# Gate and up products as seven block products, feed-forward tiles in chunks of 4, 6, 6 and 6

## The chip, the cores and the metric

The kernel runs on one core of one Trainium2 chip. The metric is the device time of one execution in microseconds (us). TensorE (PE in the rows) multiplies, VectorE (DVE) and ScalarE (ACT) work beside it, GpSimd (POOL) and SyncE (SP) mostly issue transfers.

## The reference, cut to what matters

Two layers of a transformer block follow each other, then one block of another kind that the change does not touch. Each of the two layers has two feed-forward networks (FFN 1 and FFN 2) around a mixing part, so there are four FFNs. With 512 tokens, a model width of 1024 and a hidden width of 2816:

```python
def rms_norm(x, g):
    y = xf * lax.rsqrt(jnp.mean(xf * xf, axis=-1, keepdims=True) + EPS)
    return (y * g.astype(jnp.float32)).astype(x.dtype)

def swiglu(h, w_gate, w_up, w_down):
    return (jax.nn.silu(h @ w_gate) * (h @ w_up)) @ w_down

for l in range(DEPTH):
    x = x + 0.5 * swiglu(rms_norm(x, ffn1_norm[l]), ffn1_w_gate[l], ffn1_w_up[l], ffn1_w_down[l])
    ...  # four mixers between w_in and w_out
    x = x + 0.5 * swiglu(rms_norm(x, ffn2_norm[l]), ffn2_w_gate[l], ffn2_w_up[l], ffn2_w_down[l])
    x = rms_norm(x, final_norm[l])
```

## The kernel before

The activations lie transposed: features on the 128 partitions, 8 feature tiles (k) by 512 tokens. Every fp32 operand is kept as two parts, a rounded high part (`w_hi`, `h_hi`, `hid_hi`) and the rest (`w_lo`, `h_lo`, `hid_lo`); a product is three matmuls for each k (high by high, high by low, low by high), all on L906 of `product`. ScalarE makes the high part with a copy (L1618 for weights, L1663 for the hidden tile), VectorE the low part with a subtraction (L2178, L2278).

An FFN has 22 hidden tiles of 128 rows. One tile is a gate product and an up product, 8 k each, 48 matmuls of 512 columns on one pair of PSUM banks (`gate_up`). The operand is x times its gain, and the normalising factor `rstd` of each token is multiplied in after the product, so the first tile starts before the factor is known. For each tile VectorE (`hidden`) scales the gate (L2271), ScalarE takes Silu (L1659), VectorE multiplies in up (L2273) and, behind a drain, `rstd` again (L2275), then it splits the weights of the tile after next (L2178) and makes the low part of the hidden tile (L2278). The tiles go in two halves of 11; behind each half come eight `down` products (d = 0 to 7, one for each feature tile of the output, 33 matmuls of 512 columns each), and VectorE adds half of each to x (L2317, L2338). Behind the second half of an FFN each new x tile also gets its next gain (`gained`, L2183), is split (`second_part`, L2189) and its square is summed (`add_square`, L2198, and in FFN 2 a second sum for the norm that follows the layer, `add_square_next`, L2208); PE goes on with the next stage as the tiles come ready. In FFN 1 of the second layer, VectorE still owes the final norm of the layer before, `norm_out` (L2247, eight instructions), behind the first tile. The norm factor comes to VectorE by a copy from PSUM behind a spread over the partitions (L894 on PE, L2239 and, in FFN 1 of the second layer, L2241 on VectorE).

Weights come in panels of 1 MB, the gate and the up block of a tile, into two slots of `raw`, used in turn; SP's `take` loads a slot when VectorE has split what was in it. Each engine runs its own queue in the written order and waits at semaphores (`wait_ge`); the engines' order around the change is written out by hand.

Of the kernel before, what the change touches and what calls it, by code (L numbers as in the profile page):

```python
# [14 lines left out]
P = 128  # L15
D = 1024
# [34 lines left out]
KH = KF // 2  # L51
N_HALF = KH + KD
N_FFN = 2 * N_HALF
# [13 lines left out]
assert KH % 2 and KD % 2 == 0  # L67
# [218 lines left out]
def build_program(nc, A, out):  # L286
    ctx = ExitStack()
    with ctx:
# [24 lines left out]
        hid_hi = sb("hid_hi", [P, KH, S], F32R, wide_at)  # L313
        hid_lo = sb("hid_lo", [P, KH, S], F32R, wide_at + 4 * KH * S)
# [3 lines left out]
        w_lo = sb("w_lo", [P, 2, PAN], F32R, work_at + 8 * PAN)  # L318
        raw = sb("raw", [P, 2, PAN])
        t5_bias = sb("t5_bias", [P, HEADS, T5_W])  # L320
        na_bias = sb("na_bias", [P, HEADS, NA_M * GRID_W])
        mixed = sb("mixed", [P, 2, T, G])
# [29 lines left out]
        junk = sb("junk", [P, G])  # L352
        gain_rope = sb("gain_rope", [P, 2, T, 2 * ROPE])
# [21 lines left out]
        silu, hid_full = probs, probsT  # L375
        x_gain = mix_rows[:, 0:2, :]
# [27 lines left out]
        bank = [banks[:, b * S:(b + 1) * S] for b in range(8)]  # L404

# [87 lines left out]
        hid_ready = sem("hid_ready")  # L493
        down_done = sem("down_done")
# [223 lines left out]
        def ffn_first(f, half):  # L718
            return (0 if f == 1 else PAN_FFN2) + half * N_HALF

        def hid_at(l, f, half):

            return at_layer(l, 2 * KF, (f - 1) * KF + half * KH)

        def down_at(l, f, half):
            return at_layer(l, 4 * KD, 2 * (f - 1) * KD + half * KD)
# [11 lines left out]
        def _(sp):  # L738
# [30 lines left out]
            def load_down(l, f, i, half, d, more=0):  # L769
                take(l, i, more)  # L770
                w = w_down[f][l].rearrange("(k p) n -> p k n", p=P)
                for a, b in ((0, KH // 2), (KH // 2, KH)):
                    sp.dma_start(raw[:, slot(l, i), a * P:b * P].rearrange("p (k n) -> p k n", k=b - a),
                                 w[:, half * KH + a:half * KH + b, bass.ds(d * P, P)]).then_inc(raw_loaded[slot(l, i)], 16)
# [14 lines left out]
            def load_ffn(l, f):  # L789
                for half in range(2):  # L790
                    first = ffn_first(f, half)
                    whole = l == 0 and f == 1 and half == 0
                    if whole:
                        load_gate_up(l, f, first, 0, whole=False)
                        load_gate_up(l, f, first + 1, 1)
                        sp.wait_ge(first_gate_loaded[1], 16)
                        sp.dma_start(na_mask[:, :], A["na_mask"]).then_inc(const_loaded, 16)
                        sp.dma_start(rope[:, :, :], A["rope"]).then_inc(const_loaded, 16)
                        sp.dma_start(t5_bias[:, :, :], A["t5_rel"]).then_inc(const_loaded, 16)
                    with sp.Fori(0, KH // 2 - whole) as i:  # L800
                        for c in range(2):
                            load_gate_up(l, f, first + c + 2 * whole, i * 2 + half * KH + c + 2 * whole, i)
                    load_gate_up(l, f, first + KH - 1, half * KH + KH - 1)
                    with sp.Fori(0, KD // 2) as i:
                        for c in range(2):
                            load_down(l, f, first + KH + c, half, i * 2 + c, i)
# [42 lines left out]
        def _(pool):  # L849
            pool.wait_ge(const_loaded, 16 * 3)  # L850
            for l in range(DEPTH):
                pool.wait_ge(x_ready, at_layer(l, 4, 1))
                pool.dma_start(cols[:, :], A["cols"][l]).then_inc(layer_loaded, 16)
                pool.dma_start(rows[:, :], A["rows"][l].partition_broadcast(P)).then_inc(layer_loaded, 16)
                pool.dma_start(na_bias[:, :, :], A["na_rel"][l]).then_inc(layer_loaded, 16)
                pool.wait_ge(layer_loaded, at_layer(l, 48, 48))
# [9 lines left out]
        def _(pe):  # L866
# [30 lines left out]
            def product(to, left, right, n, ready=None, hid=None, begin=True, end=True):  # L897


                for k in range(n):  # L900
                    if ready is not None:
                        pe.wait_ge(h_ready, ready + k + 1)
                    if hid is not None and k in (0, n - 1):
                        pe.wait_ge(hid_ready, hid - 1 if k == 0 else hid)
# [55 lines left out]
            def down(l, i, b, d, hid_count, more=0):  # L960

                split(l, i, more)
                pe.wait_ge(down_added, d + 1)
                product(bank[MIXED + b][:, :], w_parts(slot(l, i), KH, P, slice(None)),
                        [lambda k, x=x: x[:, k, :] for x in (hid_hi, hid_lo)], KH, hid=hid_count).then_inc(down_done, 1)

            def ffn(l, f):
                c = 0 if f == 1 else 2
                for half in range(2):
                    first, g = ffn_first(f, half), hid_at(l, f, half)  # L970
                    if half == 0:
                        n, q, next_ = ffn_norm(l, f)
                        if n == 0:
                            first_gate_up()
                        else:
                            gate_up(l, first, 0, g, ready=operand(l, c), between=lambda: sums_of_squares(n, next_))
                        spread_roots(q, next_ is not None)
                    with pe.Fori(0, KH // 2) as i:
                        for c in range(2):
                            j = c + 1 - half  # L980
                            gate_up(l, first + j, j % 2, g + i * 2 + j, i)
                    if half == 1:
                        gate_up(l, first + KH - 1, 0, g + KH - 1)
                    d = down_at(l, f, half)
                    with pe.Fori(0, KD // 2) as i:
                        for c in range(2):
                            down(l, first + KH + c, c, d + i * 2 + c, g + KH, i)
# [625 lines left out]
        def _(act):  # L1613
# [42 lines left out]
            def gate_up(l, g, b, at):  # L1656

                act.wait_ge(gate_scaled, g + 1)
                act.activation(silu[:, b, :], silu[:, b, :], ACT.Silu).then_inc(silu_ready, 1)  # L1659

            def hid_part(g, b, at):
                act.wait_ge(hid_whole, g + 1)
                act.copy(hid_hi_flat[:, at], hid_full[:, b, :]).then_inc(hid_hi_ready, 1)  # L1663

            hid_hi_flat = hid_hi[:, :, :].rearrange("p k s -> p (k s)")
# [8 lines left out]

            def ffn(l, f):
                for half in range(2):
                    first, g = ffn_first(f, half), hid_at(l, f, half)
                    if half == 0:
                        n, _, next_ = ffn_norm(l, f)
                        if n:  # L1680
                            norm_root(n, next_)

                    def tile(j, i, next_):

                        at = bass.ds(i * (2 * S) + j * S, S) if i is not None else slice(j * S, (j + 1) * S)
                        turn_ = 0 if i is None else i * 2
                        more = 0 if i is None else i
                        gate_up(l, g + turn_ + j, j % 2, at)
                        split(l, first + j + 2, next_, more)
                        hid_part(g + turn_ + j, j % 2, at)  # L1690

                    tile(0, None, PAN)
                    with act.Fori(0, (KH - 3) // 2) as i:
                        for j in (1, 2):
                            tile(j, i, PAN)
                    for j in (KH - 2, KH - 1):
                        tile(j, None, KH * P)
                    d = down_at(l, f, half)
                    if half == 0:
                        with act.Fori(0, KD // 2 - 1) as i:  # L1700
                            for c in range(2):
                                act.wait_ge(down_done, d + i * 2 + c + 1)
                                split(l, first + KH + c + 2, KH * P, i)
                        for c in range(2):
                            act.wait_ge(down_done, d + KD - 2 + c + 1)
# [1608 lines left out]
```

## Time and profile before

| what | value |
|---|---|
| median of three runs | 2427.04 us (2423.78 to 2427.71) |
| the profiled execution's own time, its span from the first to the last instruction | 2422.0 us |
| median above that span | 5.04 us |
| PE busy | 2388.1 us, 99% |
| VectorE busy | 1268.0 us, 52% |
| ScalarE busy | 923.1 us, 38% |

A busy PE is one with a matmul in flight; matmuls overlap, so the distance between starts tells what one costs, not its duration.

### The profile page before, as it was taken

Reading aid. Unit: us, or ns where it says so; the run is one execution under the profiler, and the core shown is the slowest. Engines: PE = TensorE matmul, PEld = TensorE weight load, DVE = VectorE, ACT = ScalarE, POOL = GpSimd, SP = SyncE. Lnnn points to the kernel's source line nnn. Section 1 sums busy time; section 2 is a strip of 40 time slices with the busy share of each in tenths; the row PEclk is TensorE's granted clock in tenths of the full one; section 3 lists DMA queues with packets and bytes.
Section 4 is the critical chain, followed back from the end, with each engine's and each line's share of the span. In section 5 each row is a group of like instructions: output and inputs, shape, how many; then the busy total and the mean of one; then the engine's idle time right before and its main releaser. Section 6 shows DMA issues by size and latency. Waiting matters only on the chain.

```text
span 2422.0 us, 35922 instructions
## 1 busy us (share of the span) xinstructions
PE 2388.1 (99%) x14420; PEld 1921.9 (79%) x14420; DVE 1268.0 (52%) x2017; ACT 923.1 (38%) x1425; POOL 28.5 (1%) x28
## 2 busy tenths in 40 slices
PE   8999999999999999999999999999999999999998
PEld 6888888856788888888888888667888888779687
DVE  5434454568664344574344445686543446583564
ACT  4222233477432222332122245774322224452623
POOL 2000000000000000020000000000000000000000
PEclk9999999999999999999999999999999999999999
DMA  7233333200233333343333332002333333322001
GB/s 229 81 99 106 88 94 98 81 1 19 70 87 93 98 102 86 106 122 93 100 102 84 106 98 64 19 2 72 102 87 95 104 88 118 96 87 70 2 4 70
DMA packets 322769, 201.43 MB, mean 83 GB/s; under 512 B 9888, under 2 KB 313984, under 8 KB 322272
## 3 DMA queue, kind: packets, MB, share of 16 engines
q1 hardware_dynamic: 322112, 195.68, 27.9%
q0 software_dynamic: 544, 4.18, 0.5%
q8 instruction: 78, 1.28, 0.2%
q14 instruction: 35, 0.29, 0.0%
HBM read 197.74 MB, written 2.10 MB: 83 GB/s over the span
## 4 chain that ended last, share of the span: by engine, by line
PE 93%; DVE 3%; ACT 2%; DVEq 1%; issue 0%; DMA 0%; ACTq 0%; SPq 0%
PE bank L906 74%; PE bank L1095 4%; PE bank L1126 2%; PE bank L1078 2%; PE bank L1139 2%; PE bank L1186 2%; PE bank L1431 1%; PE bank L1041 1%; PE bank L1053 0%; DVE top L2573 0%; DVE bank L2579 0%; DVEq L2558 0%; DVEq L2595 0%; PE bank L1051 0%; DVE spare_hi L2564 0%
## 5 line engine op out<-in xcount | busy, mean ns | idle before, releaser
L906 PE MATMUL bank<-h_hi,w_hi 128*128 128x512 f32 x1568 | 612.4, 391 | 0.3 <-DVE w_lo L2761 0.2
L906 PE MATMUL bank<-h_hi,w_lo 128*128 128x512 f32 x1568 | 610.1, 389 | 0.0
L906 PE MATMUL bank<-h_lo,w_hi 128*128 128x512 f32 x1568 | 610.1, 389 | 0.0
L2178 DVE TENSOR_TENSOR w_lo<-raw,w_hi 128x2048 fp32r<-128x2048 f32 (+2 forms) x197 | 407.5, 2069 | 163.4 <-ACT w_hi L1618 161.3
L1618 ACT CAST w_hi<-raw 128x2048 fp32r<-128x2048 f32 (+2 forms) x198 | 340.6, 1720 | 386.6 <-PE bank L906 344.9
L906 PEld LDWEIGHTS bank<-h_hi,w_hi 128*128 128x128 f32 x1568 | 294.3, 188 | 66.8 <-issue 5.0
L906 PEld LDWEIGHTS bank<-h_hi,w_lo 128*128 128x128 f32 x1568 | 294.3, 188 | 61.3
L906 PEld LDWEIGHTS bank<-h_lo,w_hi 128*128 128x128 f32 x1568 | 294.3, 188 | 60.7 <-issue 0.2
L1659 ACT ACTIVATE probs<-probs 128x512 f32<-128x512 f32 x88 | 55.6, 632 | 686.7 <-DVE probs L2271 686.7
L906 PE MATMUL bank<-hid_hi,w_hi 128*128 128x512 f32 x704 | 273.9, 389 | 0.0
L906 PE MATMUL bank<-hid_lo,w_hi 128*128 128x512 f32 x704 | 273.9, 389 | 0.0
L906 PE MATMUL bank<-hid_hi,w_lo 128*128 128x512 f32 x704 | 273.9, 389 | 0.0
L2271 DVE TENSOR_TENSOR probs<-bank,mixed 128x512 f32<-128x512 f32 x88 | 60.9, 692 | 406.2 <-PE bank L906 405.6
L906 PE MATMUL bank<-w_hi,h_hi 128*128 128x512 f32 (+2 forms) x448 | 159.8, 357 | 0.0
L906 PE MATMUL bank<-w_hi,h_lo 128*128 128x512 f32 (+2 forms) x448 | 158.4, 353 | 0.0
L906 PE MATMUL bank<-w_lo,h_hi 128*128 128x512 f32 (+2 forms) x448 | 158.3, 353 | 0.0
L906 PEld LDWEIGHTS bank<-hid_hi,w_hi 128*128 128x128 f32 x704 | 132.1, 188 | 27.5
L906 PEld LDWEIGHTS bank<-hid_hi,w_lo 128*128 128x128 f32 x704 | 132.1, 188 | 27.4
L906 PEld LDWEIGHTS bank<-hid_lo,w_hi 128*128 128x128 f32 x704 | 132.1, 188 | 27.4
L1126 PE MATMUL bank<-work 64*128 64x512 f32 (+2 forms) x320 | 103.5, 635 | 2.9 <-ACT probs L1852 2.9
L906 PEld LDWEIGHTS bank<-w_hi,h_hi 128*128 128x128 f32 x448 | 84.6, 189 | 10.6 <-issue 0.8
L906 PEld LDWEIGHTS bank<-w_hi,h_lo 128*128 128x128 f32 x448 | 84.6, 189 | 10.3
(436 smaller groups left out, 2642.7 us busy)
## 6 DMA issues: line engine op xcount, KB each, us to landing
raw<-in_ffn_w_up SPq DMA_DIRECT2D x88, 512.0 KB, 5.2
raw<-in_ffn_w_gate SPq DMA_DIRECT2D x87, 512.0 KB, 4.0
raw<-in_w_in SPq DMA_DIRECT2D x60, 512.0 KB, 4.5
raw<-in_ffn_w_down SPq DMA_DIRECT2D x64, 384.0 KB, 4.0
raw<-in_ffn_w_down SPq DMA_DIRECT2D x64, 320.0 KB, 3.4
raw<-in_w_out SPq DMA_DIRECT2D x24, 512.0 KB, 4.5
na_bias<-in_na_rel POOLq DMA_DIRECT2D x2, 1792.0 KB, 9.6
raw<-in_w_in SPq DMA_DIRECT2D x8, 416.0 KB, 3.7
```

Source lines behind the costliest of these rows:

```text
L906: last = pe.matmul(to, left[a](k), right[b](k), start=(begin and k == 0 and a + b == 0), stop=(end and k == n - 1 and a == 1))
L1041: last = pe.transpose(b[0:part.shape[1], j * P:(j + 1) * P], part, ident[:, :])
L1078: last = pe.matmul(to[half * HD:(half + 1) * HD], share[:, half * HD:(half + 1) * HD], value, start=begin, stop=end)
L1095: last = pe.matmul(bank[d % 4], w[:, k, cut], h[:, k, :], start=(begin and k == ks[0] and w is hi and h is h_hi), stop=(end and k == ks[-1 ...
L1126: pe.matmul(bank[SCORE + 2 * (p % 2) + j], q, k, start=True, stop=True).then_inc(scores_done, 1)
L1139: last = pe.transpose(bank[PAIR_TURNED + j][:, t * P:(t + 1) * P], pair_probs(p)[:, j, t * P:(t + 1) * P], ident[:, :])
L1186: last = pe.matmul(out2_bank(d), w[:, k, cut], h[:, k, :], start=begin and k == ks[0] and h is h_hi and w is hi, stop=end and k == ks[-1] ...
L1431: last = pe.matmul(to[rows_, unit_cut(z)], left(rows_, z, *unit), right(rows_, z, *unit), start=True, stop=True)
L1618: act.copy(w_hi[:, at, 0:n], raw[:, at, 0:n]).then_inc(hi_ready[at], 1)
L1659: act.activation(silu[:, b, :], silu[:, b, :], ACT.Silu).then_inc(silu_ready, 1)
L2178: dve.tensor_tensor(w_lo[:, at, 0:n], raw[:, at, 0:n], w_hi[:, at, 0:n].bitcast(F32), ALU.subtract)\
L2271: dve.tensor_tensor(silu[:, b, :], bank[2 * b][:, :], rstd, ALU.mult).then_inc(gate_scaled, 1)
```

## The change

Four tiles of each FFN stay as they are. The other 18 are computed from a normalised operand (x times gain times `rstd`) in three chunks of six. The gate and up weights of a tile are seen as a 2 by 2 block matrix (gate or up by the first or second four k), the operand as 2 by 2 (four k by 256 tokens), and the eight block products are replaced by seven with sums of blocks (Strassen's method in Winograd's form). Each is 4 k by 3 matmuls of 256 columns, 84 in a tile. VectorE makes the weight sums (`block_sums_of`) and the low parts (`block_second`), ScalarE the high parts (`block_first`); partial results are added up in PSUM, and ScalarE copies them between PSUM regions (`first_copy_of` and so on). The operand's sums are made once in each FFN (`normed_rows`, `mix_operands`) beside the four plain tiles. The down products go in four groups of eight, behind each chunk, of 12, 18, 18 and 18 matmuls, from panels of four (first chunk) or two d's. The table `t5_bias` now shares its memory with the sums, so GpSimd loads it in each layer, behind the last gate product of FFN 1, and `na_bias` waits for that product too. Loops are written out.

```diff
+PLAIN = 4
+CHUNKS = (PLAIN, 6, 6, 6)
+DOWN_W = [4 * P, 2 * P, 2 * P, 2 * P]
...
             for l in range(DEPTH):
                 pool.wait_ge(x_ready, at_layer(l, 4, 1))
...
+                pool.wait_ge(gate_up_done, hid_at(l, 1, KF))
                 pool.dma_start(na_bias[:, :, :], A["na_rel"][l]).then_inc(layer_loaded, 16)
+                pool.dma_start(t5_bias[:, :, :], A["t5_rel"]).then_inc(layer_loaded, 16)
```

PE's queue:

```diff
+            def down_all(l, f, c, begun=0):
+                n = CHUNKS[c]
+                down(l, f, c, 0, range(begun, n - 1))
+                down(l, f, c, 1, range(n - 1))
+                down(l, f, c, 0, [n - 1])
+                down(l, f, c, 1, [n - 1])
+                for d in range(2, KD):
+                    if d == KD - 1 and c < len(CHUNKS) - 1:
+                        tile_first(l, f, CHUNK_AT[c + 1])
+                    down(l, f, c, d, range(n))
...
+            def tile_second(l, f, j):
+                pe.wait_ge(part_split, split_at(l, f, j=j, part=1))
+                pe.wait_ge(sums_copied, copied_at(l, f, "first", j))
+                seven(l, f, j, gate_later(j), S2, N2).then_inc(products_done, 1)
...
+            def seven_tiles(l, f, c):
+                first, last = CHUNK_AT[c], CHUNK_AT[c] + CHUNKS[c] - 1
+                for j in range(first, last + 1):
+                    if j > first:
+                        tile_first(l, f, j)
+                        tile_up(l, f, j - 1)
+                        tile_last(l, f, j - 1)
+                    tile_second(l, f, j)
+                    tile_seventh(l, f, j)
+                    tile_gate(l, f, j)
+                    tile_third(l, f, j)
+                begun = 3
+                down(l, f, c, 0, range(begun))
+                tile_up(l, f, last)
+                tile_last(l, f, last)
+                down_all(l, f, c, begun)
```

ScalarE's queue, with the wait of the first two tiles of a chunk for the down products behind which their slot is free:

```diff
+            def block_first(l, f, j, part):
...
+                if j == CHUNK_AT[chunk_of(j)] or j - 1 == CHUNK_AT[chunk_of(j)]:
+                    c = chunk_of(j) - 1
+                    d = (KD // DOWN_PANELS[c]) * (DOWN_PANELS[c] - 1 + j - CHUNK_AT[c + 1]) - 1
+                    act.wait_ge(down_done, down_at(l, f, c, d) + 1)
...
+            def seven_tiles(l, f, c):
...
+                for j in range(first, last + 1):
+                    more = j < last
+                    if j > first:
+                        third_copy_of(l, f, j - 1)
+                    if more:
+                        block_first(l, f, j + 1, 0)
+                    first_copy_of(l, f, j)
+                    if more:
+                        block_first(l, f, j + 1, 1)
+                    if j > first:
+                        seven_silu(l, f, j - 1)
+                    if more:
+                        block_first(l, f, j + 1, 2)
+                    second_copy_of(l, f, j)
...
+                    if j > first:
+                        hid_first(l, f, j - 1)
+                    if more:
+                        block_first(l, f, j + 1, 3)
```

VectorE's queue:

```diff
+            def block_sums_of(l, f, j):
...
+                dve.drain()
+                dve.tensor_tensor(sums[:, 1, :], a11, a21, ALU.add)
+                dve.drain()
+                dve.tensor_tensor(a21, a21, a22, ALU.add)
+                dve.tensor_tensor(sums[:, 0, :], sums[:, 1, :], a22, ALU.add)
+                dve.drain()
+                dve.tensor_tensor(sums[:, 2, :], sums[:, 0, :], a12, ALU.add).then_inc(part_summed, 1)
...
+            def seven_tiles(l, f, c):
...
+                    if more:
+                        block_sums_of(l, f, j + 1)
+                    if j > first:
+                        seven_up(l, f, j - 1)
+                    if more:
+                        block_second(l, f, j + 1, 0)
+                    if j > first:
+                        seven_hid(l, f, j - 1)
+                    if more:
+                        block_second(l, f, j + 1, 1)
...
+                    if j > first:
+                        hid_second(l, f, j - 1)
+                    if more:
+                        block_second(l, f, j + 1, 2)
+                        block_second(l, f, j + 1, 3)
...
+                for j in range(PLAIN):
+                    plain_tile(l, f, j)
+                    if j == 0:
+                        normed_rows(l, f)
+                        if f == 1 and l:
+                            norm_out(l - 1)
+                    if j == 1:
+                        mix_operands()
+                    if j == 2:
+                        for b in (N1, T3, N2):
+                            operand_second(l, f, b, operand_part(b, True), mixes[:, b - N1], operand_part(b))\
+                                .then_inc(part_split, 1)
...
-                        if k + 2 < KD:
-                            split(l, first + KH + k + 2, KH * P)
+                    if k in (1, 3):
+                        split_down(l, f, c, k + 3)
...
-                        if k + 2 >= KD:
-                            after_ffn(l, f, k + 2 - KD)
+                    if k in (5, 7):
+                        after_ffn(l, f, (k - 5) // 2)
```

`block_first` and `block_second` work on parts 0, 1 and 2 of 1024 columns and part 3 of 512. PE needs part 0 of a tile for `tile_first`, part 1 for `tile_second` and part 3 for `tile_last`; `tile_third` needs part 2 and ScalarE's `second_copy_of`, `tile_up` its `third_copy_of` (two copies of 256 columns). `seven_up` is one VectorE sum of PSUM and SBUF (512 columns) behind `tile_up`, `seven_hid` multiplies in Silu, `hid_second` is the subtraction for the hidden tile. `mix_operands` is one instruction of 1024 columns and six of 512. The last lines are the end of an FFN: which splits of down panels and of the next stage's first two panels stand in it.

## Rows read from the trace of the kernel before

**Rows 1.** The page: busy time of PE; the chain that ended last, by engine.
```profile
PE 2388.1 (99%) x14420; PEld 1921.9 (79%) x14420; DVE 1268.0 (52%) x2017; ACT 923.1 (38%) x1425; POOL 28.5 (1%) x28
...
PE 93%; DVE 3%; ACT 2%; DVEq 1%; issue 0%; DMA 0%; ACTq 0%; SPq 0%
```

**Rows 2.** Timeline of VectorE, one tile: start us, duration us, line, shapes, idle before.
```profile
228.96 0.69 DVE L2271 TENSOR_TENSOR probs<-bank,mixed 128x512 f32<-128x512 f32 x1 [4.79 <-PE bank L906]
230.35 0.69 DVE L2273 TENSOR_TENSOR probsT<-probs,bank 128x512 f32<-128x512 f32 x1 [0.70 <-ACT probs L1659]
231.13 0.69 DVE L2275 TENSOR_TENSOR probsT<-probsT,mixed 128x512 f32<-128x512 f32 x1
232.15 2.29 DVE L2178 TENSOR_TENSOR w_lo<-raw,w_hi 128x2048 fp32r<-128x2048 f32 x1 [0.33 <-ACT w_hi L1618]
234.35 0.69 DVE L2278 TENSOR_TENSOR hid_lo<-probsT,hid_hi 128x512 f32 x1
239.84 0.69 DVE L2271 TENSOR_TENSOR probs<-bank,mixed 128x512 f32<-128x512 f32 x1 [4.79 <-PE bank L906]
```

**Rows 3.** Timeline of PE, matmuls of 256 columns: first and last of 159.
```profile
2187.03 0.28 PE L906 MATMUL bank<-w_hi,h_lo 128*128 128x256 f32 x1
...
2205.99 0.28 PE L906 MATMUL bank<-w_lo,h_hi 128*128 128x256 f32 x1
```

**Rows 4.** DMA issues: KB each, median us from issue to landing.
```profile
raw<-in_ffn_w_up SPq DMA_DIRECT2D x88, 512.0 KB, 5.2
...
na_bias<-in_na_rel POOLq DMA_DIRECT2D x2, 1792.0 KB, 9.6
```

**Rows 5.** Timeline of ScalarE in the tile of rows 2.
```profile
230.22 1.90 ACT L1618 CAST w_hi<-raw 128x2048 fp32r<-128x2048 f32 x1
232.02 0.61 ACT L1663 CAST hid_hi<-probsT 128x512 f32 x1
```

**Rows 6.** Groups by line and form, other sizes: count, busy us, mean ns.
```profile
L1618 ACT CAST w_hi<-raw 128x1408 fp32r<-128x1408 f32 x64 | 87.9, 1374 | 247.0 <-PE bank L906 247.0
...
L2073 ACT COPY work<-bank 128x256 f32<-128x256 f32 x8 | 3.2, 394 | 0.0
...
L2178 DVE TENSOR_TENSOR w_lo<-raw,w_hi 128x1408 fp32r<-128x1408 f32 x64 | 104.0, 1624 | 18.0 <-ACT w_hi L1618 15.9
```

**Rows 7.** Timeline of VectorE, the eight instructions of a whole x.
```profile
2197.57 5.39 DVE L2247 SCALAR_TENSOR_TENSOR xT<-xT,cols,mixed 128x512 f32<-128x512 f32 x8 [0.23 <-issue]
```

**Rows 8.** Timeline of PE and VectorE, FFN 1 of the second layer, start of its second tile.
```profile
1050.25 0.48 PE L906 MATMUL bank<-h_hi,w_hi 128*128 128x512 f32 x1
...
1051.89 0.69 DVE L2271 TENSOR_TENSOR probs<-bank,mixed 128x512 f32<-128x512 f32 x1
```

**Rows 9.** Timeline of VectorE, end of FFN 2, first layer: tile 6 of x.
```profile
1028.28 0.69 DVE L2338 SCALAR_TENSOR_TENSOR xT<-bank,xT 128x512 f32<-128x512 f32 x1 [2.27 <-PE bank L906]
...
1030.35 0.69 DVE L2189 TENSOR_TENSOR h_lo<-mixed,h_hi 128x512 fp32r<-128x512 f32 x1 [0.74 <-ACT h_hi L1636]
...
1031.93 0.69 DVE L2208 TENSOR_TENSOR mixed<-mixed,probsT 128x512 f32<-128x512 f32 x1
1033.30 2.29 DVE L2178 TENSOR_TENSOR w_lo<-raw,w_hi 128x2048 fp32r<-128x2048 f32 x1 [0.68 <-ACT w_hi L1618]
1035.75 0.69 DVE L2338 SCALAR_TENSOR_TENSOR xT<-bank,xT 128x512 f32<-128x512 f32 x1 [0.16 <-PE bank L906]
```

**Rows 10.** Timeline of PE there: last down matmul; sums of squares.
```profile
1035.33 0.39 PE L906 MATMUL bank<-hid_hi,w_lo 128*128 128x512 f32 x1
...
1041.26 0.95 PE L879 MATMUL bank<-ones,mixed 128*128 128x1 f32 x8
```

**Rows 11.** Timeline of VectorE, end of FFN 1, first layer: tile 6 of x.
```profile
368.36 0.69 DVE L2338 SCALAR_TENSOR_TENSOR xT<-bank,xT 128x512 f32<-128x512 f32 x1 [3.06 <-PE bank L906]
...
372.70 2.29 DVE L2178 TENSOR_TENSOR w_lo<-raw,w_hi 128x2048 fp32r<-128x2048 f32 x1 [0.86 <-ACT w_hi L1618]
```

**Rows 12.** Busy time and granted clock (PEclk) in the last 6 us.
```profile
2416.00:2422.00 6.00, 0.00 (x0) 0.00 (x0) 0.92 (x2) 0.67 (x2) 0.00 (x0) 0.79 0.86 341
```

More of the change, by code:

```diff
@@ L789, in load_ffn @@
             def load_ffn(l, f):
[L790 to L806, printed above, removed]
+                first = ffn_first(f)
+                for c, n in enumerate(CHUNKS):
+                    for j in range(CHUNK_AT[c], CHUNK_AT[c] + n):
+                        begin = l == 0 and f == 1
+                        load_gate_up(l, f, first + tile_panel(j), j, whole=not begin or j > 0)
+                        if begin and j == 1:
+                            sp.wait_ge(first_gate_loaded[1], 16)
+                            sp.dma_start(na_mask[:, :], A["na_mask"]).then_inc(const_loaded, 16)
+                            sp.dma_start(rope[:, :, :], A["rope"]).then_inc(const_loaded, 16)
+                    for d in range(0, KD, DOWN_W[c] // P):
+                        load_down(l, f, c, d)
             for l in range(DEPTH):
@@ L958, in first_gate_up, with down @@
                 pe.wait_ge(ones_ready, 1)
[L960 to L965, printed above, removed]
+            def down(l, f, c, d, ks):
+                n, w = CHUNKS[c], DOWN_W[c]
+                i = ffn_first(f) + down_panel(c, d)
+                to = bank[down_bank(c, d)]
+                if 0 in ks:
+                    split(l, i)
+                    before = [down_at(l, f, c_, d_) for c_ in range(c + 1) for d_ in range(KD)
+                              if down_bank(c_, d_) == down_bank(c, d) and (c_, d_) < (c, d)]
+                    if before:
+                        pe.wait_ge(down_added, before[-1] + 1)
+                hi, lo = w_parts(slot(l, i), n, w, slice(d * P % w, d * P % w + P))
+                for k in ks:
+                    if d < 2:
+                        pe.wait_ge(hid_ready, hid_at(l, f, CHUNK_AT[c] + k) + 1)
+                    pe.matmul(to, hi(k), hid_hi[:, k, :], start=(k == 0), stop=False)
+                    pe.matmul(to, hi(k), hid_lo[:, k, :], start=False, stop=False)
+                    last = pe.matmul(to, lo(k), hid_hi[:, k, :], start=False, stop=(k == n - 1))
+                if n - 1 in ks:
+                    last.then_inc(down_done, 1)
@@ L967, in ffn @@
             def ffn(l, f):
                 c = 0 if f == 1 else 2
[L969 to L987, printed above, removed]
+                first = ffn_first(f)
@@ new lines, in ffn @@
+                n, q, next_ = ffn_norm(l, f)
+                if n == 0:
+                    first_gate_up()
+                else:
+                    gate_up(l, first, 0, hid_at(l, f, 0), ready=operand(l, c), between=lambda: sums_of_squares(n, next_))
+                spread_roots(q, next_ is not None)
+                for j in range(1, PLAIN):
+                    gate_up(l, first + tile_panel(j), j % 2, hid_at(l, f, j))
+                down_all(l, f, 0)
+                pe.wait_ge(down_added, down_at(l, f, 0, 4) + 1)
@@ L989, in project @@
+                for c in range(1, len(CHUNKS)):
+                    seven_tiles(l, f, c)
             def project(l):
@@ new lines, in ffn @@
+                late_second(l, f, B11)
+                late_second(l, f, T4)
+                for d in range(2):
+                    down_add(l, f, 0, d)
+                for j in range(2):
+                    ks = slice(HALF_K + 2 * j, HALF_K + 2 * j + 2)
+                    last = operand_second(l, f, B21 + j, h_lo[:, ks, :], late_rows[j][:, :, :], h_hi[:, ks, :])
+                last.then_inc(part_split, 1)
+                for d in (2, 3):
+                    down_add(l, f, 0, d)
+                block_sums_of(l, f, PLAIN)
```

500 lines of the change are left out of this document (366 added, 134 removed).

## The prediction, made before the change was run

> **What bounds the kernel now.** I read the page first: PE is busy for 99% of the span and stands on 93% of the chain that ended last; VectorE and ScalarE have half or more of their time free [rows 1]. So a gain must come out of what PE streams, and a loss out of places where PE comes to wait. Second, the timeline of one feed-forward tile. VectorE takes up a tile every 239.84 − 228.96 = 10.88 us [rows 2]; that is PE's pace, 48 matmuls at 10.88/48 = 0.2267 us with no gap. Third, a stretch where matmuls of 256 columns follow each other: 158 steps in 18.96 us, 0.1200 us each [rows 3]. Read as a line, that is (0.2267 − 0.1200)/256 = 0.417 ns a column and 13.3 ns for each matmul whatever its width. Half the columns thus cost 53% of the time. Last, the stage boundaries, since the change makes four of them in an FFN where there were two.
>
> The sum is made on the profiled span, 2422.0 us; the median of the runs is 5.0 above it, and I carry that over. About 0.2% (4.9 us) is what a measurement of this kernel tells from no change.
>
> **Products.** A tile takes 84 × 0.1200 = 10.08 us in place of 10.88. 18 tiles in 4 FFNs: 72 × 0.80 = **57.6 us saved**. The down products are the same 528 matmuls an FFN, only ordered otherwise.
>
> A page speaks of the same step: the Trainium skill, "TensorE: Matmul & The Clock Gate", section on the back-to-back issue gap, gives columns over 2.4 GHz plus 2.5 ns. By it the tile would go from 10.36 to 9.17 us, and 72 tiles would save 86 us. The trace has 11 ns more for each matmul at both widths, and the measured steps stand in the sum.
>
> **VectorE and ScalarE inside a chunk.** Prices first. On VectorE, 512 columns take 0.69 us; the next independent instruction starts 0.09 before the end, one behind a drain 0.09 after it [rows 2]. So 512 columns occupy 0.60, or 0.78 before a drain; 1024 columns, between 0.69 and the 1.62 of 1408 [rows 6], are 1.22 (occupying 1.13), and 1536 are 1.76. ScalarE: 1.05 for 1024 columns, 1.47 for 1536, between 0.61 and 1.37 [rows 5, 6]; a PSUM copy of 256, 0.39 by the nearest row, which writes to SBUF [rows 6]. A copy within PSUM is not in the trace; I bound it by 0.3 and 0.7. A tile on VectorE: the four sums with drains 2.9, three low parts of 1024 columns 3.4, four instructions of 512 at 0.6 to 0.75, one short drain: 9.0 us of 10.08. ScalarE has some 6.0 us.
>
> Order matters as much as the sum. Count from PE's start of `tile_first(j)`. VectorE's sums for tile j+1 are done at 2.4; `seven_up(j-1)` waits for PE's second product, 3.1; low part 0 ends at 4.9; PE's third product ends at 4.32, Silu at 5.15, `seven_hid` at 5.95, part 1 at 7.1, `hid_second` 7.7, parts 2 and 3 at 9.4. That is 0.7 before the next tile starts, so VectorE holds the pace. Queued behind its wait for Silu are three low parts; PE asks for the earliest of them only in the next tile. On ScalarE `first_copy_of` ends at 2.2 where PE asks at 4.32, `second_copy_of` at 6.4 where PE asks at 8.64. No stall: 0. If VectorE needed over 0.7 us more, PE would pay the excess in each of 60 tiles. Weights: still 1 MB a tile; a slot is free at 9.4, the transfer lands in 5.2 [rows 4], and the sums need it 9 us later: 0.
>
> **Entry of a chunk.** PE's order is `tile_first` of the new tile, down product 7, `tile_second`. ScalarE's is `block_first` of the next tile, part 0, then `first_copy_of`, for which `tile_second` waits. That `block_first` waits for down product 7, so the copy queued behind it cannot be early. From the end of product 7 (t = 0): seen by ScalarE at 0.2, rounding until 1.25, copy 1.16 to 1.56, PE goes on at 1.7. Meanwhile VectorE adds product 7 until 0.9 and makes the sums until 3.85; ScalarE rounds parts 1 and 2 until 5.9, and only behind them `second_copy_of` until 6.2; PE asked for it at 1.7 + 3 × 1.44 = 6.0 and waits 0.3 more. 2.0 us a chunk, 12 chunks: **24.5 us lost**. Ends: without the second wait 20, with copies of 0.7 us 31.
>
> **Plain tiles.** VectorE's own work for a tile is 6.08 us, Silu start to the end of `hid_lo` [rows 2]. New beside it: `normed_rows`, eight instructions, 5.4 [rows 7]; `mix_operands`, 5.4; three low parts, 3.5. Count from PE's start of tile 1; VectorE begins tile 0 at 1.04 (1.64 where two copies precede it [rows 8], 0.6 less with one). It ends tile 0 and the rows at 12.4, tile 1 at 18.6, the mixing at 23.95, tile 2 and the low parts at 33.3; PE ended tile 3 at 32.72. Its last `hid_lo` comes at 39.4. PE has only 18 down matmuls that do without it, until 36.8 (before, there were 30): it waits 2.7 us. In FFN 1 of the second layer `norm_out` adds another 5.4 in the same place, so VectorE begins tile 1 at 18.9: the split for tile 3, done 5.5 into a tile [rows 2], is ready at 24.4 where PE asks at 21.84, that for the down panel 0.4 late, and the last `hid_lo` at 45.9 against 39.85. 2.6 + 0.4 + 6.1 = 9.1. Together 3 × 2.7 + 9.1 = **17.2 us lost**. Ends: 6 if half of the new work fits into gaps, 27 if it takes 2.5 us more in each FFN.
>
> **End of an FFN.** A down product of the last group takes 18 × 0.2267 = 4.08 us where it took 7.48. VectorE's work for an x tile in FFN 2 stays: 4.25 without a split, 7.3 with one of 2048 columns [rows 9], 5.3 with one of 1536 (it fills the 0.74 of waiting and adds the rest). From product 0: tiles 1 to 7 start at 3.2, 8.5, 12.75, 18.05, 22.3, 29.6 and 33.85, the last square is added at 38.2. PE is through its products at 25.15, gets the next stage's first panel at 29.6, and its sums of squares wait until 38.2; before, they began 5.7 us behind the last product [rows 10], which would be 30.85. 7.4 us, twice: 14.8. In FFN 1 there is no second sum: 3.5 and 6.6 [rows 11], tile 5 ends at 25.3: 0.2, twice. **15.2 us lost.** Ends: 8 and 18.
>
> **At nothing.** Behind a chunk's last tile PE has 21 down matmuls (4.8 us) beside Silu, `seven_hid`, one split of a down panel on ScalarE and `hid_lo` (3.5 us). GpSimd's new wait holds back `na_bias`, its mask sums and the table; attention waits for them, but the input projection, some 480 matmuls at about 0.2 us, lies between; uncovered it is twice two transfers of 9.6 us [rows 4]. SP's queue loses the table at the start and gets no later wait.
>
> **Sum.** 57.6 − 24.5 − 17.2 − 15.2 = 0.7 us gained: 2421.3 on the span, **2426.3** on the median.
>
> **The rivals.**
> *Boundaries cheaper.* VectorE's backlog in plain tiles and at the end does not reach PE as I laid it out: at the lower ends 6 and 8 in place of 17.2 and 15.2, and 20 at the entries, the gain is 57.6 − 34 = 23.6, 2403; half of the way is 2415. For it: VectorE is idle for 4.79 us of a tile now [rows 2]. Against it: the new work stands ahead of the tile in a written order.
> *Slower: VectorE sets the pace of the block tiles.* Place: `block_sums_of` to part 3, 9.0 us of work and 0.7 us of slack. From 0.7 us more in a tile on it decides; at 0.4 us beyond that, 60 × 0.4 = 24 us, 2450. For it: eleven instructions, four drains and a wait for ScalarE ahead of most of them; against it: each price is a row.
> *The clock.* In the last 6 us, with no matmul, the granted clock is 0.79 of full speed [rows 12], a mean over the 2.4 and the 1.2 GHz level; until then, PE is busy for 99% of the span [rows 1]. The change makes three idle stretches of 4.5 to 6 us. If the low level then held for as long as the idle, 15 us of work would lose half its pace: 7.5 us, 2434. The Trainium skill, the same page, section on HAM oscillation, warns of loops that let PE idle, since the clock is halved behind it; no run here shows it in mid-kernel.
> *Weight change hidden.* If the 13.3 ns vanished in the new products, 84 × 0.1067 = 8.96 a tile, 81 us more gained, 2345. That is nearly the page's rule above; the measured step of 0.1200 speaks against it [rows 3].
>
> **How the numbers follow.** Forecast, the gain eaten at the boundaries, 2420 to 2432: 0.44, of which 0.07 falls under 2422.2 and 0.06 over 2431.9. Cheaper boundaries 0.27, VectorE's pace 0.18, the clock 0.09 (0.03 of it within 0.2%), weight change 0.02. Faster 0.07 + 0.27 + 0.02 = 0.36; same 0.31 + 0.03 = 0.34; slower 0.06 + 0.18 + 0.06 = 0.30. Range: the forecast and the clock whole, three quarters of the cheaper case and two fifths of VectorE's: 0.44 + 0.09 + 0.20 + 0.07 = 0.80, 2408 to 2442.
>
> **What would show it.** Right: 256-column steps of 0.120 us and 10.1 us between block tiles; twelve pairs of waits of PE, 1.7 us for a ScalarE copy behind down product 7 and 0.3 for the next; 2.7 us (6 in FFN 1 of the second layer) for `hid_lo` in the down products of the first group; some 4.5 us for the split behind each FFN 2. Wrong: tiles over 10.3 us apart with PE waiting for VectorE, entries without a wait, or a granted clock below 1 behind them.

## The result, and the profile after

The changed kernel takes 2443.5 us (median of 7 runs, 2440.0 to 2454.5) where the kernel before takes 2427.0; the medians are 16.5 us apart. The ratio is 1.0055, with a 95% interval of 1.0034 to 1.0076, so the changed kernel is slower. The forecast was 2426.3, its range ended at 2442. The profiled executions differ by 16.7 us (2438.7 against 2422.0 of span), so the trace can be read for the cause. Some executions of either kernel (by their mean clock one of seven of the changed kernel's, eight of twelve in the second experiment) run some 35 us of the last 100 at half the granted clock and come out about 12 us longer; none of the readings below comes from there, but the profiled spans of the third and fifth experiment hold it.

The page of the changed kernel: busy time and instructions, then the chain that ended last.

```profile
PE 2355.1 (97%) x17012; PEld 2009.1 (82%) x17012; DVE 1654.7 (68%) x2594; ACT 1151.4 (47%) x1949; POOL 30.9 (1%) x30
...
PE 77%; DVE 13%; ACT 5%; DVEq 3%; issue 1%; DMA 0%; ACTq 0%; SPq 0%
```

TensorE is busy for 33 us less than before [rows 1], and still the span is longer: the chain now leaves it for VectorE and ScalarE for a fifth of the span. TensorE's waits, grouped, say where (total, number, longest):

```profile
PE bank L1139 <- ACT bank L1923: 18.0, 12, 1.5
PE bank L1047 <- DVE w_lo L2468: 17.9, 5, 4.0
PE bank L1116 <- DVE hid_lo L2559: 11.0, 4, 4.2
...
PE bank L1139 <- DVE more_lo L2643: 2.2, 12, 0.2
```

None of the four is in the kernel before. In the timeline of TensorE each is found where the prediction looked for it, but for one:

```profile
68.83 0.50 PE L1116 MATMUL bank<-hid_hi,w_hi 128*128 128x512 f32 x1 [2.37 <-DVE hid_lo L2559]
89.76 0.35 PE L1139 MATMUL bank<-ops_hi,more_hi 128*128 128x256 f32 x1 [1.50 <-ACT bank L1923]
94.49 0.36 PE L1139 MATMUL bank<-ops_hi,w_hi 128*128 128x256 f32 x1 [0.19 <-DVE more_lo L2643]
...
376.57 0.50 PE L1047 MATMUL bank<-w_hi,h_hi 128*128 128x512 f32 x1 [3.81 <-DVE w_lo L2468]
...
1038.69 0.50 PE L1047 MATMUL bank<-h_hi,w_hi 128*128 128x512 f32 x1 [3.95 <-DVE w_lo L2468]
```

These are a plain tile's hidden rows, the two waits at a chunk's entry, the end of FFN 1 and the end of FFN 2. The end of FFN 1, where the prediction had 0.2 us [rows 11], waits 3.81 us, and 3.85 in the second layer. VectorE and GpSimd at that place:

```profile
355.30 0.97 DVE L2473 TENSOR_SCALAR mixed<-xT,cols 128x512 f32<-128x512 f32 x1
...
359.33 0.68 DVE L2694 SCALAR_TENSOR_TENSOR xT<-bank,xT 128x512 f32<-128x512 f32 x1
...
360.62 2.71 DVE L2468 TENSOR_TENSOR w_lo<-raw,w_hi 128x1536 fp32r<-128x1536 f32 x1
363.26 1.63 DVE L2479 TENSOR_TENSOR h_lo<-mixed,h_hi 128x512 fp32r<-128x512 f32 x1
364.98 1.47 DVE L2488 TENSOR_TENSOR mixed<-mixed,probs 128x512 f32<-128x512 f32 x1
366.37 0.68 DVE L2694 SCALAR_TENSOR_TENSOR xT<-bank,xT 128x512 f32<-128x512 f32 x1
```
```profile
354.83 12.64 POOL L1003 TENSOR_TENSOR na_bias<-na_bias,na_mask 128x448 f32<-128x448 f32 x8 [11.08 <-DMA t_bias<-in_t_rel]
```

While GpSimd adds the mask, operations with both inputs in SBUF that take 0.69 us for 512 elements elsewhere take up to 1.6 (three of the four take 1.47 to 1.63, one 0.82), and 1536 elements take 2.71 in place of 1.75; only the additions that read a PSUM bank keep their 0.68 us. The new wait of GpSimd on the last gate and up tile put the eight additions exactly here.

The granted clock, in stretches of 2 us behind the wait at 376.57 (busy time of each engine, then the clock, the DMA share and GB/s):

```profile
376.00:378.00 2.00, 1.43 (x5) 1.19 (x6) 1.60 (x3) 0.21 (x1) 0.00 (x0) 0.90 0.27 24
378.00:380.00 2.00, 2.00 (x6) 1.58 (x5) 1.47 (x3) 0.94 (x2) 0.00 (x0) 0.50 0.90 308
380.00:382.00 2.00, 2.00 (x8) 1.55 (x8) 1.17 (x3) 0.81 (x2) 0.00 (x0) 0.75 0.50 193
382.00:384.00 2.00, 2.00 (x11) 1.64 (x10) 1.23 (x2) 2.00 (x2) 0.00 (x0) 1.00 0.00 0
```

TensorE runs at 1.2 GHz for about 3 us after it stood idle: 6 matmuls in 2 us in place of 11 a little later. The same follows the other three ends of an FFN and the waits at 729, 1080 and 1101 us, but not those at 69 and 1764 us.

### The profile page after: what moved, and what is told of

The parts are those of the page before. It is cut to its first block, busy times and chain, and to the rows that moved or that the text cites. A ratio compares the mean times of both kernels' runs of the same rounds, so it can differ in the third digit from the quotient of the medians.

```text
span 2438.7 us, 41315 instructions
## 1 busy us (share of the span) xinstructions
PE 2355.1 (97%) x17012; PEld 2009.1 (82%) x17012; DVE 1654.7 (68%) x2594; ACT 1151.4 (47%) x1949; POOL 30.9 (1%) x30
## 4 chain that ended last, share of the span: by engine, by line
PE 77%; DVE 13%; ACT 5%; DVEq 3%; issue 1%; DMA 0%; ACTq 0%; SPq 0%
PE bank L1047 16%; PE bank L1139 9%; PE bank L1141 9%; PE bank L1140 9%; PE bank L1116 5%; PE bank L1117 5%; PE bank L1118 5%; PE bank L1315 4%; DVE w_lo L2468 3%; PE bank L1346 2%; PE bank L1298 2%; PE bank L1359 2%; ACT w_hi L1838 2%; PE bank L1406 2%; PE bank L1651 1%
## 5 line engine op out<-in xcount | busy, mean ns | idle before, releaser
L2468 DVE TENSOR_TENSOR w_lo<-raw,w_hi 128x2048 fp32r<-128x2048 f32 (+2 forms) x117 | 241.5, 2064 | 153.6 <-ACT w_hi L1838 153.5
L1140 PE MATMUL bank<-h_lo,w_hi 128*128 128x256 f32 x864 | 244.5, 283 | 0.0
L1141 PE MATMUL bank<-h_hi,w_lo 128*128 128x256 f32 x864 | 244.5, 283 | 0.0
L1139 PE MATMUL bank<-h_hi,w_hi 128*128 128x256 f32 x864 | 244.4, 283 | 0.0
L1139 PE MATMUL bank<-ops_hi,more_hi 128*128 128x256 f32 x576 | 163.8, 284 | 18.0 <-ACT bank L1923 18.0
L2647 DVE TENSOR_TENSOR w_lo<-raw,w_hi 128x1024 fp32r<-128x1024 f32 x144 | 175.4, 1218 | 3.2 <-ACT w_hi L1911 3.2
L1047 PE MATMUL bank<-h_hi,w_hi 128*128 128x512 f32 x416 | 166.7, 401 | 10.7 <-DVE w_lo L2468 10.3
L1047 PE MATMUL bank<-h_lo,w_hi 128*128 128x512 f32 x416 | 164.4, 395 | 0.0
L1047 PE MATMUL bank<-h_hi,w_lo 128*128 128x512 f32 x416 | 164.1, 394 | 0.0
L1141 PE MATMUL bank<-ops_hi,more_lo 128*128 128x256 f32 x576 | 162.9, 283 | 0.0
```

Source lines behind the costliest of these rows:

```text
L1047: last = pe.matmul(to, left[a](k), right[b](k), start=(begin and k == 0 and a + b == 0), stop=(end and k == n - 1 and a == 1))
L1139: pe.matmul(columns_at(to), w_hi_[:, k, :], x_hi[:, k, :], start=(begin and k == 0), stop=False, skip_group_check=True)
L1140: pe.matmul(columns_at(to), w_hi_[:, k, :], x_lo[:, k, :], start=False, stop=False, skip_group_check=True)
L1141: last = pe.matmul(columns_at(to), w_lo_[:, k, :], x_hi[:, k, :], start=False, stop=(k == HALF_K - 1), skip_group_check=True)
L2468: dve.tensor_tensor(w_lo[:, at, 0:n], raw[:, at, 0:n], w_hi[:, at, 0:n].bitcast(F32), ALU.subtract)\
L2647: dve.tensor_tensor(w_lo[:, at, cut], raw[:, at, cut], w_hi[:, at, cut].bitcast(F32), ALU.subtract)\
```

## The experiments

All are compared with runs of the kernel before on the same chip; against those the changed kernel stands at 1.0055. What an edit gives is read from the span of its profile, the ratio or the median.

**Mask additions later.** GpSimd waits for the end of FFN 1 ahead of them:

```diff
                 pool.wait_ge(layer_loaded, at_layer(l, 64, 64))
+                pool.wait_ge(x_ready, at_layer(l, 4, 2))
```

> One edit to the changed kernel (2443.5 us): GpSimd's eight mask additions, which ran beside the last down products of FFN 1, wait for the end of that FFN and so run beside the input projection. Theory: they slow VectorE down there (its 1536-element subtraction took 2.71 us beside them and 1.76 us without). Then TensorE's wait at the end of each FFN 1 falls from 3.8 us to under 0.5, the granted clock behind it stays at 1, and with about 1.7 us of lost clock each the time is 2432 to 2434 us. Rival A: VectorE's backlog there comes from the new order of panels, as behind FFN 2: the wait stays at 3.5 to 4 us, 2442 to 2445. Rival B: the additions slow VectorE in the projection as much: the end of FFN 1 is mended, but the time comes back before the first scores, over 2440.

Measured 2429.2 us, ratio 1.0003 (0.9979 to 1.0026); the span fell by 12.0 us to 2426.7. The same operations of VectorE, then GpSimd's, then TensorE's step from the last down product (L1119) to the projection (L1048):

```profile
360.13 1.75 DVE L2469 TENSOR_TENSOR w_lo<-raw,w_hi 128x1536 fp32r<-128x1536 f32 x1
361.80 0.68 DVE L2480 TENSOR_TENSOR h_lo<-mixed,h_hi 128x512 fp32r<-128x512 f32 x1
362.58 0.69 DVE L2489 TENSOR_TENSOR mixed<-mixed,probs 128x512 f32<-128x512 f32 x1
```
```profile
383.38 10.99 POOL L1004 TENSOR_TENSOR na_bias<-na_bias,na_mask 128x448 f32<-128x448 f32 x8 [38.60 <-DVEq L2775]
```
```profile
373.39 0.39 PE L1119 MATMUL bank<-hid_hi,w_lo 128*128 128x512 f32 x1
373.62 0.39 PE L1048 MATMUL bank<-w_hi,h_hi 128*128 128x512 f32 x1
```

The durations are back, the wait is gone, and from the first projection matmul to the first scores it takes 114.70 us, as before (114.71), so the additions cost nothing there. VectorE has little beside them at that place, and its one subtraction of 2048 elements takes 2.36 us where 2.29 is usual. Both rivals fall. This one line is worth 12 to 14 of the 16.5 us (12.0 between the spans, 14.3 between the medians).

**ScalarE's order at a chunk's entry.**

```diff
+                    if j == first:
+                        first_copy_of(l, f, j)
+                        block_first(l, f, j + 1, 0)
+                        second_copy_of(l, f, j)
+                        for part in (1, 2, 3):
+                            block_first(l, f, j + 1, part)
+                        continue
```

> One edit to the changed kernel (2443.5 us): at the first tile of each chunk ScalarE does the two copies of the running sums ahead of the parts of the next tile's weights that it now does before them. Theory: the 1.5 us and 0.2 us waits at each of 12 entries (2.2 us a chunk over its matmuls' own pace) are ScalarE's order alone: both are gone, 12 x 1.7 to 2.0 = 20 to 24 us, 2419 to 2424 us. Rival: VectorE's three sums of the next tile begin only behind its addition of down product 7 and take most of 5.8 us; with the first wait gone the second tile's first product waits for them, 0.5 to 1.5 us at each entry, and half or less of the gain is left: 2430 to 2440.

The span fell by 21.2 us to 2417.5, inside the forecast; ratio 0.9966 (0.9943 to 0.999). The median of the runs, 2426.9 us (2415.8 to 2429.7), lies above the forecast. Of the four waits the two of a chunk's entry, the first and the last, are no longer in the list; TensorE's largest in the FFNs are

```profile
PE bank L1047 <- DVE w_lo L2475: 18.0, 5, 4.1
PE bank L1116 <- DVE hid_lo L2566: 11.1, 4, 4.3
```

and no new one appears: VectorE has the next tile's first part split at 94.3 us, 5.0 us behind the entry, and TensorE wants it 5.8 us behind. The rival falls, with 0.8 us to spare.

**Hidden rows before the second down panel**, on ScalarE and on VectorE alike:

```diff
-                else:
-                    split_down(l, f, 0, 4 * (j + 2 - PLAIN))
+                elif j + 1 < PLAIN:
+                    split_down(l, f, 0, 0)
                 hid_second(l, f, j)
+                if j + 1 == PLAIN:
+                    split_down(l, f, 0, 4)
```

> One edit to the changed kernel (2443.5 us): behind the fourth plain tile of each FFN, ScalarE and VectorE split the tile's hidden rows before the second down panel, not after it. Theory: the wait for hid_lo at the first down products (2.4, 2.2, 4.2 and 2.2 us) shrinks by a panel's two halves, about 2 us each, and the half clock behind the wait at 730 us goes with it: 8 to 11 us, 2432 to 2436 us. Rival: the second panel is then late by as much at the fifth down product, or the wait was for the hidden product itself: 2441 to 2445.

Ratio 1.001 (0.9987 to 1.0033), median 2435.3: 8 us, as the theory had it. The waits for `hid_lo` fall from 11.0 to 3.7 us in four, and the half clock at 730 us is gone. The largest that is left is 2.41 us in the second layer's FFN 1.

```profile
PE bank L1116 <- DVE hid_lo L2561: 3.7, 4, 2.4
```

**TensorE kept busy at the ends of the FFNs.**

```diff
+                for _ in range(15):
+                    pe.matmul(bank[4][:, :], hid_hi[:, 0, 0:P], hid_hi[:, 1, :], start=True, stop=True)
```

> One edit to the changed kernel (2443.5 us): at the end of each FFN TensorE does 15 products of 512 columns into a bank that nobody reads (3.4 us at full clock), in the time in which it waits for the next panel's split (3.8 to 4.0 us). No other engine's work changes and the wait ends when it did. Theory: the granted clock fell to 0.5 behind these waits because TensorE stood idle, and each drop cost about 1.7 us: the clock stays at 1 at all four places and the time is 2435 to 2438 us. Rival: the drops have another cause or cost nothing that counts: clock 0.5 behind the places as before, or 2442 to 2446 us.

Measured 2442.2 us, ratio 1.0045 (1.0025 to 1.0065): a gain of 1 us, where 5 to 8 was expected. At the ends of FFN 1 the theory holds: the clock stays up behind them,

```profile
376.00:378.00 2.00, 1.53 (x7) 1.05 (x6) 1.80 (x3) 0.02 (x1) 0.00 (x0) 1.00 0.19 16
378.00:380.00 2.00, 2.00 (x10) 1.64 (x9) 1.27 (x2) 1.14 (x2) 0.00 (x0) 1.00 0.87 279
```

and from the projection's first matmul to the scores it takes 114.84 us in place of 116.46, in the second layer 114.86 in place of 116.51: a drop costs 1.6 us. Behind FFN 2 it fails: the faster TensorE then waits for VectorE's last `h_lo`, 1.86 us in place of 0.24,

```profile
1042.68 0.50 PE L1047 MATMUL bank<-h_hi,w_hi 128*128 128x512 f32 x1 [1.86 <-DVE h_lo L2481]
```

and the clock falls behind that wait. In the changed kernel the drop ran while VectorE was late anyway, and here it comes after, where nothing hides it. From the entry of the last chunk to the next wait for a weight split (1079.91 us in the changed kernel, 1080.14 here) it takes 140.71 us in place of 137.52, and at the second layer's FFN 2 the loss is again 3.2 us (170.22 in place of 167.06 to the next wait behind it). So the filling gives back 3.3 us at two places and loses 6.4 at the other two; the small gain that remains comes with half clocks at 729 and 1590 us that this execution does not have, 1.5 us each.

**One operation less at the end of FFN 2.** For FFN 2 alone, ScalarE takes the row from xT with the gain as scale, and VectorE subtracts in one step:

```diff
-                    else:
-                        gained(h, k, x_gain[:, k % 2, :], col("final_norm", k), first_gain[:, k:k + 1])
...
+                    else:
+                        dve.wait_ge(h_hi_ready, h + k + 1)
+                        dve.scalar_tensor_tensor(h_lo[:, k, :], xT[:, k, :], tail_gains[:, k:k + 1],
+                                                 h_hi[:, k, :].bitcast(F32), ALU.mult, ALU.subtract).then_inc(h_ready, 1)
```

> One edit to the changed kernel (2443.5 us): behind the down products of FFN 2, VectorE no longer makes the scaled row (0.55 us) for ScalarE to split; ScalarE takes it from xT with the gain as its scale, and VectorE makes the low half from xT in one operation with the gain. This takes about 0.8 us from VectorE for each of 8 products. Theory: the 3.95 us wait behind FFN 2 is VectorE's backlog (its addition of product 6 came 8 us after the product); without it the wait is under 1 us at both places, no half clock follows, and the time is 2430 to 2435 us. Rival: the last rows' low halves are what sets the first gate product's end, and they come no earlier; the wait only moves behind the first matmul: 2440 to 2444.

Median 2436.4, ratio 1.0027 (1.0 to 1.0054): about 7 us by the medians, a little less than expected, and the interval overlaps that of the changed kernel. The waits behind the two ends of FFN 2 shrink and don't vanish; behind the first they are

```profile
1038.86 0.51 PE L1048 MATMUL bank<-h_hi,w_hi 128*128 128x512 f32 x1 [1.60 <-DVE w_lo L2474]
1044.88 0.50 PE L1048 MATMUL bank<-h_hi,w_hi 128*128 128x512 f32 x1 [0.93 <-DVE h_lo L2777]
```

So it is VectorE's backlog; the edit takes the two waits of one place from 4.19 to 2.53 us, the half clock behind them goes too, and the rest of the backlog stays. Part of the rival holds: the second wait, for the last low halves, grows from 0.24 to 0.93 us.

**The four together.** The edits are the first, second, third and fifth.

> The four edits together: mask additions behind the end of FFN 1, ScalarE's copies first at a chunk's entry, hidden rows split before the second down panel, and the one operation at the end of FFN 2. Theory: the waits lie behind one another on TensorE, so the gains add: 12 + 21 + 8 + 10 = 51 us from 2443.5, so 2390 to 2396 us, below the kernel before by 1.2 to 1.5%. Rival: with TensorE 2 us earlier in each chunk VectorE no longer keeps up (9.0 of 10.1 us in a tile), and the ends of the FFNs stall again: 2405 to 2415.

Measured 2393.0 us (2387.8 to 2401.3), ratio 0.984 (0.9805 to 0.9875): the gains add, and the version is faster than both kernels, 1.6% than the one before. TensorE's largest waits in the FFNs:

```profile
PE bank L1049 <- DVE w_lo L2484: 5.6, 3, 2.4
PE bank L1118 <- DVE hid_lo L2575: 4.0, 4, 2.8
...
PE bank L1049 <- DVE h_lo L2789: 1.9, 2, 1.0
```

**The output norm later, too.**

```diff
                         normed_rows(l, f)
-                        if f == 1 and l:
-                            norm_out(l - 1)
+                    if j + 1 == PLAIN and f == 1 and l:
+                        norm_out(l - 1)
```

> As the run before it, and the output norm of the first layer (eight operations of 0.69 us on VectorE) moves from behind the first plain tile of the second layer's FFN 1 to behind the fourth. Theory: the waits of 2.4 us for a panel's low half and of about 2 us for the hidden rows that were left in that FFN go: 4 to 5 us below the run before it, 2386 to 2391. Rival: the additions to the residual then come late for the banks of down products 4 to 7, and the time is the same or up to 3 us above it.

Measured 2392.1 us, no different from the run before it. The rival held: in that FFN the wait of 2.4 us for a panel's low half is gone and that of 2.8 us for the hidden rows became 1.20, but one of 4.76 us came up for a bank that VectorE's late addition frees. From the last wait behind the first layer's FFN 2 to the second layer's scores the profiles have 467.56 us in place of 469.28, 1.7 us that the spread of the runs hides.

```profile
1066.56 0.50 PE L1118 MATMUL bank<-hid_hi,w_hi 128*128 128x512 f32 x1 [1.20 <-DVE hid_lo L2575]
1078.41 0.76 PE L1118 MATMUL bank<-hid_hi,w_hi 128*128 128x512 f32 x1 [4.76 <-DVE xT L2712]
```

**The mask additions at the end of FFN 1 in the kernel before.**

```diff
                 pool.wait_ge(layer_loaded, at_layer(l, 48, 48))
+                pool.wait_ge(down_done, down_at(l, 1, 1) + KD - 2)
```

> One edit to the kernel before (2427 us): GpSimd's eight mask additions wait until six of the last eight down products of FFN 1 are done. Theory: they slow VectorE beside them in this kernel too (1.62 us to about 2.5 for a panel's low half, 0.69 to 1.2 to 1.6 for 512 elements), but VectorE has 3.06 us to spare at each product here, so TensorE waits at most 1 to 2 us more at each FFN 1: 2427 to 2431 us. Rival: VectorE's longer operations in the changed kernel came from its own traffic, not from GpSimd: durations as before.

Measured 2429.9 us, ratio 1.0004 (0.9976 to 1.0032). VectorE beside the additions:

```profile
362.62 0.69 DVE L2339 SCALAR_TENSOR_TENSOR xT<-bank,xT 128x512 f32<-128x512 f32 x1 [3.06 <-PE bank L907]
...
364.10 2.58 DVE L2179 TENSOR_TENSOR w_lo<-raw,w_hi 128x1408 fp32r<-128x1408 f32 x1
366.60 1.64 DVE L2190 TENSOR_TENSOR h_lo<-mixed,h_hi 128x512 fp32r<-128x512 f32 x1
368.32 1.47 DVE L2199 TENSOR_TENSOR mixed<-mixed,probs 128x512 f32<-128x512 f32 x1
370.10 0.69 DVE L2339 SCALAR_TENSOR_TENSOR xT<-bank,xT 128x512 f32<-128x512 f32 x1 [0.31 <-PE bank L907]
```

The same lengthening without any of the change, and it costs next to nothing: from the first up product to the first scores it takes 470.0 us where the kernel before takes 469.7. The idle time of 3.06 us at each down product, which the change had used up, takes it (0.31 is left). The rival falls.

## Why the prediction was wrong

**The products** came out as predicted. A chunk's own matmuls (504 of 256 columns at 0.1200 us and 144 of 512 at 0.2267) make 93.12 us, and the measured chunk from 89.76 to 185.08 us is 95.32.

**VectorE within a chunk** keeps up, as predicted: TensorE has no wait inside a chunk but those at its entry. The rival in which VectorE sets the pace of the block tiles, which would have ended near this time, is refuted: the time is right for another reason.

**The entry of a chunk** was right, cause and size: 95.32 less 93.12 is 2.2 us, 26.4 over 12, where 24.5 stood, and the second experiment took 21 of them away.

**The plain tiles** were right in place and nearly in size: 13.3 us of waits where 17.2 stood. But three of these waits are followed by a half clock, at about 1.5 us each: from the wait at 729.32 to the entry at 751.77 it takes 22.45 us, and in the fourth experiment, without the drop, 20.94 (727.87 to 748.81). With it the term is 17.8.

**The end of FFN 2** was right in cause, VectorE's backlog, and below the 7.4 us: from one FFN's sums of squares to the next's it takes 364.49 us in place of 362.04. This is 2.4 longer where 1.8 stood, and with the other terms at their measured sizes it leaves about 6.4 us for each end. The half clock behind the wait runs while VectorE is late anyway; the fourth experiment took it away alone and lost by it.

**The step that failed** is the one costed "at nothing": GpSimd's new wait. The prediction asked who waits for the mask sums and found the input projection ahead of that. It didn't ask what the sums run beside. They were moved from the second tile of FFN 1, where VectorE has time to spare, to the last down products, where the change had filled VectorE. So the end of FFN 1, put at 0.2 us, takes 4.0 us of wait (4.20 from start to start where 0.23 is usual) and 1.6 to 1.7 of half clock behind it, 11.3 us over two layers; the first experiment gives back 12.0. The price stood in the trace of the kernel before, at 41.75 and 44.52 us, in rows that were passed over:

```profile
41.75 2.84 DVE L2178 TENSOR_TENSOR w_lo<-raw,w_hi 128x2048 fp32r<-128x2048 f32 x1 [0.33 <-ACT w_hi L1618]
44.52 1.64 DVE L2278 TENSOR_TENSOR hid_lo<-probsT,hid_hi 128x512 f32 x1
```
```profile
39.62 12.00 POOL L860 TENSOR_TENSOR na_bias<-na_bias,na_mask 128x448 f32<-128x448 f32 x8 [9.19 <-DMA na_bias<-in_na_rel]
```

These take 2.29 and 0.69 us without GpSimd.

**The clock**, a rival at 0.09 and 7.5 us, was given too small a chance: two ends of FFN 1 and three plain waits make some 8 us. That this is near the price is partly luck, since it was worked out for the two ends of FFN 2, where the fourth experiment got nothing back for the drop, and for one plain wait. It wasn't an alternative to the other losses but came on top of waits of 2 to 4 us that the forecast itself contained.

The sum again, in us:

| term | predicted | measured |
|---|---|---|
| entries of 12 chunks | 24.5 | 26.4 |
| plain tiles, with the clock | 17.2 | 17.8 |
| ends of FFN 2, with the clock | 14.8 | about 12.8 |
| ends of FFN 1, with the clock | 0.4 | 11.3 |
| less the products | -57.6 | -57.6 |
| sum | -0.7 | about 10.7 |

Of the 6 us that are left to the 16.7 between the profiles, 2.2 lie ahead of the first up product (22.84 us in place of 20.68; the profiles of the experiments have it anywhere from 20.70 to 22.96, the one made from the kernel before at 22.45) and 1.5 in the second layer's attention, where the clock falls between 1560 and 1600 us, as it also does in that one. The first is a half clock too: until 15.4 us TensorE steps by 0.43 us for 512 columns, as it does behind the wait at 1038.69, though the clock row reads 1.00 there,

```profile
12.00 0.63 PE L1083 MATMUL bank<-h_lo,w_hi 128*128 128x512 f32 x1
12.43 0.63 PE L1084 MATMUL bank<-h_hi,w_lo 128*128 128x512 f32 x1
```

while the profile of the kernel before steps by 0.23 from 11.57 us on. Both differ from execution to execution in either kernel and are not the change. About 2 us I can't place. The lengthening beside GpSimd is shown in two kernels, put in and taken away, and its price at the ends of FFN 1 by the first experiment; the clock at the plain tiles is read from single profiles.

With the mask additions out of the way the changed kernel is at a ratio of 1.0003 to the one before, as the forecast said: what seven products save, the seams between the stages take back. The four edits, three orders of instructions and one operation less, give back some 50 of the 68 us in the first four rows.

## What to carry to other kernels

When an instruction is moved "to where nobody waits for it", look also at what it will run beside, and price it from a row in which the two engines already ran side by side. A saving that leaves an engine with little to spare makes every seam (entry, exit, end of a stage) a wait of that engine's backlog; read its lag there, not its mean busy share. A wait of TensorE that is forecast at 2 to 4 us should carry the price of a half clock behind it (1.5 to 1.7 us here), unless something else is late there anyway.

## What the runs showed of the hardware

GpSimd's additions of 448 elements (1.58 us each, eight in 12.64) lengthen most of VectorE's operations on SBUF beside them: at the ends of FFN 1 0.69 to between 0.82 and 1.64 with two inputs, 0.49 to between 0.60 and 1.31 with one, while an addition with a PSUM operand stays at 0.68 or 0.69. Not all of them: in the kernel before one with two inputs keeps its 0.69 at 40.73 us, and beside the projection one of 2048 elements takes 2.36 in place of 2.29. The Trainium skill, SBUF — State Buffer, section "SBUF: two separate sides", has VectorE and GpSimd share a port pair that one instruction holds to its end, for VectorE operations with two SBUF inputs among others; the trace agrees in the operations that it lengthens and in leaving alone the one that reads PSUM, and no run here shows why some others keep their time. GpSimd pays too: the eight took 12.64 us there and 10.99 beside the projection.

Of the waits of 2.2 to 2.4 us some were followed by a granted clock of 0.50 and some not, the same wait differently in different executions (729 us in this profile, not in the fourth experiment's). Inside the FFNs every wait of 3.6 us and over was followed by it, and in the fourth experiment both of 1.86 us.
